# Tail values over four slabs, four warm-up matmuls, a last norm with tokens on partitions, and stores in five parts

## The edit

The four pieces of the tail's values move from slab 17 to the four retention value steps; the turned retention values get places of their own, since the attention's values must live longer. The warm-up runs four matmuls instead of six. The first squares rotate through three PSUM places instead of two, and the first root comes ahead of a weight split in ScalarE's order. The last norm's sums are taken with tokens on partitions (two columns), root and reciprocal work on those, and two diagonal matrices spread the result over all partitions with two matmuls. The last residual and square run in two halves, the gain of chunk 7 comes after the root, three idle matmuls stand between the steps, and the products and stores go in five parts.

```diff
-OUT_PARTS = [(0, 3), (3, 6), (6, 8)]
+OUT_PARTS = [(0, 1), (1, 3), (3, 5), (5, 7), (7, 8)]
-WARM_UP = 6
+WARM_UP = 4
...
-        vT2 = vT[:, :, :].rearrange("p b n -> p (b n)").rearrange("p (h n) -> p h n", h=RET_H)
+        vT2 = [s1("prob")[:, 0:3 * P], s1("prob")[:, 3 * P:], s1("qz")[:, 0:3 * P], s1("lf")]
+        diag = kpad[:, 0, 0:2 * P].rearrange("p (b n) -> p b n", b=2)
+        def first_square(m):
+            return (X[0], X[1], W[3])[m % 3][:, 0:T]
...
+            def last_gain(m, t):
+                act.activation(h[:, bass.ds(m, 1), t:], h[:, bass.ds(m, 1), t:], ACT.Copy,
+                               scale=prm[:, bass.ds(PRM_G + DC * G_LAST + m, 1)]).then_inc(gain_done, 1)
             def residual_tail(p, m, b, n, t):
                 act.wait_ge(acc_done, 8 * p + m - 1)
+                if isinstance(p, int) and p in FINAL and isinstance(m, int) and m == DC - 1:
+                    act.wait_ge(last_half, 1)
+                    act.activation(sq[:, b, t:t + P], h[:, m, t:t + P], ACT.Square).then_inc(sq_half, 1)
+                    act.wait_ge(evac_done, n)
+                    act.activation(sq[:, b, t + P:], h[:, m, t + P:], ACT.Square).then_inc(sq_ready, 1)
+                    return
...
-                if m >= 2:
-                    act.wait_ge(acc_done, m - 1)
-                act.activation(X[m % 2][:, 0:T], h[:, m, :], ACT.Square).then_inc(sq_ready, 1)
+                if m >= 3:
+                    act.wait_ge(acc_done, m - 2)
+                act.activation(first_square(m), h[:, m, :], ACT.Square).then_inc(sq_ready, 1)
...
+                if s == 2:
+                    act.wait_ge(eps_set, 3)
+                    sqrt_stat(0)
                 if s:
                     hi_ahead(s // 4, s % 4, K8A, K8A)
                 if s == 2:
-                    act.wait_ge(eps_set, 3)
-                    sqrt_stat(0)
...
-            sqrt_stat(FINAL[0], T_B)
+            act.wait_ge(stat_mm, FINAL[0] + 1)
+            act.activation(tok[:, :], X[3][:, 0:2], ACT.Sqrt, scale=1.0 / D, bias=eps[:, 0:1]).then_inc(root_ready, 1)
+            act.wait_ge(sq_half, 1)
+            act.wait_ge(sq_ready, 8 * FINAL[0] + 8)
+            last_gain(DC - 1, T_B)
...
+            def last_residual(bank, n, coef):
+                dve.wait_ge(mm_done, n)
+                for b, (done, k) in enumerate(((last_half, 1), (evac_done, 2))):
+                    own = h[:, DC - 1, T_B + P * b:T_B + P * b + P]
+                    dve.scalar_tensor_tensor(own, W[bank][:, T_B + P * b:T_B + P * b + P], coef, own, ALU.mult,
+                                             ALU.add).then_inc(done, k)
...
-            norm_factor(FINAL[0], T_B)
-            dve.wait_ge(r_ready, FINAL[0] + 1)
+            dve.wait_ge(root_ready, 1)
+            dve.reciprocal(tok[:, :], tok[:, :]).then_inc(tok_ready, 1)
+            dve.wait_ge(tok_ready, 1)
+            for b in range(2):
+                dve.tensor_scalar(diag[:, b, :], ident, tok[:, b:b + 1], None, ALU.mult).then_inc(diag_ready, 1)
+            dve.wait_ge(rep_mm, 1)
             for a, e in OUT_PARTS:
                 dve.wait_ge(gain_done, e)
-                factor = rinv[:, META:T].rearrange("p (k n) -> p k n", k=1).to_broadcast([P, e - a, SEQ])
+                factor = X[2][:, 0:SEQ].rearrange("p (k n) -> p k n", k=1).to_broadcast([P, e - a, SEQ])
...
+            def keep_warm(n):
+                for _ in range(n):
+                    mm(X[0][:, 0:T], vT[:, 0, 0:P], vT[:, 0, 0:T], True)
-            def last_stat(p, t):
+            def last_stat(p):
                 pe.wait_ge(acc_done, 8 * p + 7)
-                pe.matmul(X[3][:, t:T], ones, acc[:, t:], start=True, stop=False, skip_group_check=True)
+                for b in range(2):
+                    mm(X[3][:, b:b + 1], acc[:, T_B + P * b:T_B + P * b + P], ones[:, 0:1], b == 0)
+                keep_warm(1)
+                pe.wait_ge(sq_half, 1)
+                mm(X[3][:, 0:1], sq[:, 1, T_B:T_B + P], ones[:, 0:1], False)
                 pe.wait_ge(sq_ready, 8 * p + 8)
-                pe.matmul(X[3][:, t:T], ones, sq[:, 1, t:], start=False, stop=True, skip_group_check=True).then_inc(stat_mm, 1)
+                mm(X[3][:, 1:2], sq[:, 1, T_B + P:], ones[:, 0:1], False).then_inc(stat_mm, 1)
+                keep_warm(2)
+                for b in range(2):
+                    pe.wait_ge(diag_ready, b + 1)
+                    ins = mm(X[2][:, P * b:P * b + P], ones, diag[:, b, :], b == 0)
+                ins.then_inc(rep_mm, 1)
...
-            def tail_values(k):
-                c = k - 3
-                if c == 0:
-                    pe.wait_ge(ft_ready, FOX_PAIRS + 1)
-                if c >= 0:
-                    w = 2 * (T - 2 * P)
-                    for b in range(3):
...
+            def tail_values(c):
+                w = 2 * (T - 2 * P)
+                for b in range(3):
...
             def ret_values(hd):
...
+                tail_values(hd)
                 for b in range(3):
...
-                            between=tail_values if s == FOX_AT[TAIL] + 3 else None)
...
+            pe.wait_ge(fo_lo, FOX_PAIRS + 2)
```

More of the change, by code:

```diff
@@ L203, in build @@
         eps = sb("eps", [P, 3])
+        tok = sb("tok", [P, 2])
         acc = sb("acc", [P, T])
@@ L306, in build @@
             sem(x) for x in ("sig_ready", "mix_ready", "mix_hi", "mix_lo"))
-        gain_done, out_ready, out_sent = sem("gain_done"), sem("out_ready"), sem("out_sent")
+        gain_done, last_half, sq_half, root_ready, tok_ready, diag_ready, rep_mm, out_ready, out_sent = (
+            sem(x) for x in ("gain_done", "last_half", "sq_half", "root_ready", "tok_ready", "diag_ready", "rep_mm",
+                             "out_ready", "out_sent"))
         block = ctx.enter_context(nc.Block())
@@ L524, in residual_tail @@
                 if isinstance(p, int) and p in FINAL:
-                    act.activation(h[:, bass.ds(m, 1), t:], h[:, bass.ds(m, 1), t:], ACT.Copy,
-                                   scale=prm[:, bass.ds(PRM_G + DC * G_LAST + m, 1)]).then_inc(gain_done, 1)
+                    last_gain(m, t)
                 else:
@@ L686, in ret_vT @@
                     act.wait_ge(rs_ready, 3 * hd + 2)
-                act.activation(vT2[:, hd, :], X[2][:, 0:3 * P], ACT.Copy).then_inc(rt_ready, 1)
+                act.activation(vT2[hd], X[2][:, 0:3 * P], ACT.Copy).then_inc(rt_ready, 1)
             def ret_square(hd):
@@ L730, in _ @@
                         ret_decay(2 * (s - RET_S + 1) + k)
-                if s == FOX_AT[TAIL] + 3:
-                    fox_hi(TAIL)
                 if s == RET_S + 1:
@@ L736, in _ @@
                     ret_square(s - RET_V - 1)
+                if s == RET_V + RET_H:
+                    fox_hi(TAIL)
                 if s > RET_SUM:
@@ L900, in add_square @@
                     dve.wait_ge(acc_done, 8 * p + m)
-                src = X[b][:, 0:T] if isinstance(p, int) and p == 0 else sq[:, b, t:]
+                src = first_square(m) if isinstance(p, int) and p == 0 else sq[:, b, t:]
                 dve.tensor_tensor(acc[:, t:], acc[:, t:], src, ALU.add).then_inc(acc_done, 1)
@@ L1029, in group @@
                         if j % 2 and t == T_B and p in FINAL and isinstance(i, int) and j == 3:
-                            residual(p, DC - 1, j - 1, 4 * (g + i) + j + 1, 2, coef, t)
+                            last_residual(j - 1, 4 * (g + i) + j + 1, coef)
                         elif j % 2 and t == T_B:
@@ L1256, in _ @@
                     fox_probs(FOX_AT.index(s - 2))
-                if s - 4 in FOX_AT:
+                if s - 4 in FOX_AT[:FOX_PAIRS]:
                     fox_lo(FOX_AT.index(s - 4))
+                if s == RET_V + RET_H + 1:
+                    fox_lo(TAIL)
                 if s - 1 in FOX_AT:
@@ L1690, in fox_values @@
                 ins.then_inc(fo_mm, 1)
-            def tail_values(k):
-                c = k - 3
-                if c == 0:
-                    pe.wait_ge(ft_ready, FOX_PAIRS + 1)
-                if c >= 0:
-                    w = 2 * (T - 2 * P)
-                    for b in range(3):
[L1700 to L1704, removed]
+            def tail_values(c):
+                w = 2 * (T - 2 * P)
+                for b in range(3):
+                    r = BLK[b][1] - BLK[b][0]
+                    ins = mm(X[3][:, FOX_W + w * c:FOX_W + w * c + w], vT[0:r, b, P * c:P * c + P],
+                             probT[0:r, 0, P * b + w * c:P * b + w * c + w], b == 0)
+                if c == CC - 1:
+                    ins.then_inc(fo_mm, 1)
             def fox_turn_v():
@@ L1736, in ret_scores @@
                     if i == 0 and b == 2:
-                        pe.wait_ge(fo_lo, FOX_PAIRS + 2)
+                        pe.wait_ge(fo_lo, FOX_PAIRS)
                     for part in range(2):
@@ L1751, in ret_values @@
                     pe.wait_ge(rs_ready, 6)
+                tail_values(hd)
                 for b in range(3):
```

(10 more changed lines are left out.)

## What the kernel has to compute

```python
def forgetting_attention(q, k, v, log_f, valid):
    ...
    p = jax.nn.softmax(logits, axis=-1)
    outs.append(jnp.einsum('bhqk,bkhd->bqhd', p, vf[:, :q1]))
    ...

def rms_norm(x, g):            # the first norm
    y = xf * lax.rsqrt(jnp.mean(xf * xf, axis=-1, keepdims=True) + EPS)
    return (y * g.astype(jnp.float32)).astype(x.dtype)

def second_block(...):
    for l in range(DEPTH_2):
        h = h + 0.5 * swiglu(rmsnorm(h, ffn1_norm[l]), ...)
        h = h + hybrid_mixer_2(rmsnorm(h, mix_norm[l]), ...)
        h = h + 0.5 * swiglu(rmsnorm(h, ffn2_norm[l]), ...)
    h = rmsnorm(h, final_norm)
    return h[:, N_META:]
```

## The kernel as it stood

| | before |
|---|---|
| time, median of 3 runs | 1488.77 us (1487.96 to 1489.11) |
| the profiled execution: its time, its span | 1487.87 us, 1486.1 us |
| TensorE busy | 1474.7 us, 99% |
| VectorE, ScalarE, GpSimd busy | 1035.4 us (70%), 768.4 us (52%), 499.3 us (34%) |
| chain that ended last | PE 98%, DVE 1% |
| granted TensorE clock, mean | 0.998 |

### Profiler output for the unedited kernel

One profiled execution on the slowest core, in us unless ns is written; L12 is line 12 of the kernel. 1 busy time (PEld: TensorE's weight loads), 2 busy tenths in 40 slices (PEclk: granted clock), 3 DMA queues, 4 the chain that ended last, 5 costly groups with the idle time before them and its releaser, 6 DMA issues.

```text
span 1486.1 us, 31209 instructions
## 1 busy us (share of the span) xinstructions
PE 1474.7 (99%) x11533; PEld 1433.2 (96%) x11533; DVE 1035.4 (70%) x1562; ACT 768.4 (52%) x1086; POOL 499.3 (34%) x207
## 2 busy tenths in 40 slices
PE   9999999999999999999999999999999999999997
PEld 7999999989999999999999999999999999999986
DVE  6428888758756768889765644755548888877753
ACT  6546655544544445567544544544435557644553
POOL 5542000433344404610243343444420650043453
PEclk9999999999999999999999999999999999999999
DMA  7335566654655545445555554655544445556662
GB/s 263 117 97 160 172 191 193 214 161 156 183 170 192 176 135 166 139 135 164 172 179 174 192 190 128 184 170 193 195 149 143 147 137 171 174 176 183 194 227 94
DMA packets 65820, 250.97 MB, mean 169 GB/s; under 512 B 7248, under 2 KB 8656, under 8 KB 65744
## 3 DMA queue, kind: packets, MB, share of 16 engines
q1 hardware_dynamic: 65744, 249.92, 53.9%
HBM read 248.84 MB, written 1.05 MB: 168 GB/s over the span
## 4 chain that ended last, share of the span: by engine, by line
PE 98%; DVE 1%; issue 0%; ACT 0%; DVEq 0%; ACTq 0%
PE W L1465 27%; PE W L1466 27%; PE W L1467 27%; PE W L1544 5%; PE XP L1569 3%; PE W L1543 3%; PE XQ L1569 2%; PE W L1512 1%; PE W L1513 1%; PE W L1514 1%; PE XQ L1491 0%; PE XQ L1670 0%; PE XP L1575 0%; DVE rinv L882 0%; PE XQ L1722 0%
## 5 line engine op out<-in xcount | busy, mean ns | idle before, releaser
L405 POOL TENSOR_TENSOR wlo<-raw,whi 128x1024 fp32r<-128x1024 f32 (+1 forms) x183 | 480.0, 2627 | 949.3 <-ACT whi L462 949.3
L1465 PE MATMUL W<-xh,whi 128*128 128x272 f32 (+2 forms) x2400 | 692.1, 288 | 0.0
L1467 PE MATMUL W<-xh,wlo 128*128 128x272 f32 (+2 forms) x2400 | 686.7, 286 | 0.0
L1466 PE MATMUL W<-xl,whi 128*128 128x272 f32 (+2 forms) x2400 | 685.2, 286 | 0.0
L462 ACT ACTIVATE whi<-raw 128x1024 fp32r<-128x1024 f32 (+1 forms) x437 | 481.9, 1109 | 125.1 <-PE W L1467 100.5
L1465 PEld LDWEIGHTS W<-xh,whi 128*128 128x128 f32 x2400 | 452.0, 188 | 3.9 <-issue 2.5
L1467 PEld LDWEIGHTS W<-xh,wlo 128*128 128x128 f32 x2400 | 452.1, 188 | 0.0
L1466 PEld LDWEIGHTS W<-xl,whi 128*128 128x128 f32 x2400 | 451.8, 188 | 0.3
L876 DVE TENSOR_TENSOR wlo<-raw,whi 128x1024 fp32r<-128x1024 f32 (+1 forms) x253 | 334.2, 1322 | 79.9 <-ACT whi L462 79.7
L1465 PE MATMUL W<-ax,whi 128*128 128x272 f32 (+2 forms) x838 | 240.8, 287 | 0.1
L1466 PE MATMUL W<-ax,whi 128*128 128x272 f32 (+2 forms) x838 | 240.5, 287 | 0.0
(11 more groups left out here) (250 smaller groups left out, 1224.4 us busy)
## 6 DMA issues: line engine op xcount, KB each, us to landing
raw<-in_w SPq DMA_DIRECT2D x358, 512.0 KB, 3.6
raw<-in_w SPq DMA_DIRECT2D x80, 704.0 KB, 4.1
h<-in_hT SPq DMA_DIRECT2D x4, 272.0 KB, 4.6
scr<-in_cst SPq DMA_DIRECT2D x1, 1000.0 KB, 9.4
out<-h SPq DMA_DIRECT2D x2, 384.0 KB, 2.7
raw<-in_w SPq DMA_DIRECT2D x2, 256.0 KB, 3.8
cst<-in_cst SPq DMA_DIRECT2D x1, 472.0 KB, 7.3
out<-h SPq DMA_DIRECT2D x1, 256.0 KB, 3.1
```

Source lines behind the costliest of these rows:

```text
L405: pool.tensor_tensor(wlo[:, j, 0:cols], raw[:, j, 0:cols], whi[:, j, 0:cols].bitcast(F32), ALU.subtract).then_inc(lo_ready[j], 1)
L1465: pe.matmul(out, whi[:, j, w], mh, start=start and k == 0, stop=False, skip_group_check=True)
L1466: pe.matmul(out, whi[:, j, w], ml, start=False, stop=False, skip_group_check=True)
L1467: ins = pe.matmul(out, wlo[:, j, w], mh, start=False, stop=stop and k == len(rhs) - 1, skip_group_check=True)
```

## Measured

The kernel needs nearly the same time, 0.25% less.

| | before | after |
|---|---|---|
| time, median of 20 runs each | 1488.69 us (1487.92 to 1494.81) | 1486.30 us (1485.81 to 1486.85) |
| ratio of the mean times, 95% interval | | 0.9975 (0.9966 to 0.9983) |
| lower level: runs, median | 13 runs, 1488.12 us | 20 runs, 1486.30 us |
| upper level: runs, median | 7 runs, 1493.14 us | none |
| the profiled execution: its time, its span | 1487.87 us, 1486.1 us | 1486.76 us, 1485.0 us |

By the means the change made the kernel 0.25% faster. The runs of before lie on two levels about 5 us apart with nothing between them; those of after lie on one. The means differ by 1490.10 - 1486.32 = 3.8 us: 1488.33 - 1486.32 = 2.0 us is the lower level coming down (all means), and 0.35 x 5.07 = 1.8 us is the upper level going away (7 of 20 runs, 5.07 us above the others in the mean).

What follows compares the result with a forecast made beforehand. TensorE, busy for 99% of the span, was taken to bound the kernel. The end 1.6, the tail's values 0.4 and the warm-up 0.2 us sum to 2.2 us saved, giving 1486.6 us, range 1485.1 to 1488.4.

Steps and rivals of the forecast that it cites:

- The end: Last norm, products and stores: products start 1.1 us earlier, first store leaves roughly 0.5 us sooner after that, together 1.6 us.
- The tail's values: Moved pieces at four places: only about 0.1 us of switching between kinds of matmul saved at each, 0.4 us.
- the work itself moves: Tail's values: their matmul work is done elsewhere, not removed, so only 0.4 us of switching is saved.
- the chance of 0.70 for a time within 0.2%: Whole kernel: 0.70 for a time within 0.2% of before, against 0.25 for faster and 0.05 for slower.
- The warm-up: Kernel start: two fewer warm-up matmuls, first slab near 6.75 instead of 7.12; later loads may hold back part, 0.2 us.
- The way to a slower time: Start: four warm-up matmuls leave TensorE slow through the first two slabs, some 5 us added, near 1491.5 us; slower 0.05.

## Review

### Why the prediction met the time and missed half of the gain

The main cause of the measured gain, 3.8 us between the means, has two parts of similar size. One is in every execution: the new end is worth 1.4 to 1.5 us and the shorter warm-up about 0.5. The other is TensorE's clock: behind the tail's values in slab 17 (the attention values of the last 16 queries, four pieces of three 32-column matmuls) it falls to 1.2 GHz for some 10 us in a part of the executions, which costs about 5 us each time. In the kernel before 36 of 74 runs had that cost; with the pieces moved to four slabs none had it. In the 20 runs of each kernel it makes 1.8 us of the mean. In an ordinary execution, at the full clock (the lower level of before's times), the move is worth nothing.

- **The end, forecast 1.6 us: right.** The forecast took 1.1 us from a shorter chain to the products, with a reciprocal over two columns instead of 256, and 0.5 us from an earlier first store (its steps to the products add up to 0.05 us less than it wrote, which changes nothing). The traces show 1.1 and 0.4 us. The reciprocal alone fell by 1.6 us; from its end to the products, through two diagonal matrices and two matmuls, now pass 1.1 us. The kernel before with only the new end took 1486.89 us where before's lower level was 1488.31.
- **The tail's values, forecast 0.4 us: the step that failed.** It said that only the switching between kinds of matmul would be saved and that "the work itself moves", and it put the clock in the middle of the kernel at nothing. The switching saved nothing: 3.59 us left slab 17 and 3.57 us came back at the four heads, and with this part alone the lower level stayed (1488.67 against 1488.40 us). What the step missed is the clock, 1.8 us in the mean of the 20 runs. Between 84 and 89 us the profile shows TensorE busy without a gap, but twelve of its matmuls there are of 32 columns and take mostly the time of their weight loads (0.87 us of loads beside a piece of 0.86 us). With the pieces put back into the kernel after, 6 of 12 runs took 4.7 us more, and the trace of one of them shows the granted clock at 0.50 from 88.4 to 98.6 us, right behind the last piece. With the pieces doubled all 6 runs were 9.6 to 11.2 us above the lower level of 1486.4, and the trace of one shows 0.50 for 13.6 us. With an idle matmul of 272 columns behind each piece none of 11 lay on an upper level (a twelfth run, of 1871.5 us, is unexplained); and with the pieces moved, and nothing else, none of 12. Why few columns close together let the clock fall, and why only in some executions, stays open.
- **The baseline hid it.** The forecast started from three runs and one profile, all on the lower level. With 13 of 20 runs there that is no rarity, and the chance of 0.70 for a time within 0.2% rests on it. The time, 1486.3 us for a forecast of 1486.6, came out well because it too was a lower level against a lower level, and by some luck: the 0.4 us that the switching didn't give and the 0.3 us that the warm-up gave beyond its forecast nearly cancel. The ratio of the means, 0.9975, holds the upper level as well, and with it the change is beyond 0.2%.
- **The warm-up, forecast 0.2 us: the size was off.** The forecast took its floor from the moment when the first slab's weights are split, 6.63 us, and from one start in which the clock rose early. With six matmuls the first slab started between 7.12 and 8.42 us in four traces, with four between 6.64 and 7.30 us in four others; only the start at 6.64 us waited for that split, 0.50 us. With six put back into the kernel after the time was about 0.5 us longer.
- **The way to a slower time named the right thing in the wrong place.** It feared a clock that stays low through the first two slabs after a short warm-up, at 5 us. No run shows that: the 20 runs of after lie within 1.1 us. A cost of 5 us by the clock was in the kernel before, 80 us further on, and the change removed it; that the two sizes agree is chance.

The Trainium skill, in "TensorE: Matmul & The Clock Gate", section "HAM oscillation — how this bites in real kernels", names idle gaps of TensorE, there waits for DMA, as what drops the clock. This case differs, and the measurement decides: in the trace that shows the fall TensorE has no wait in slab 17 (its busy time is 4.40 of the 4.40 us ahead of it), and 6 of 12 runs of that kernel lay on the upper level. The same page says in Part 1 that the moment of the rise varies from run to run of one kernel; the traces, one each of four kernels with six warm-up matmuls, fit that, with these six taking between 4.71 and 5.81 us.

### What to carry to other kernels

Look at all the times before pricing a change against their median: two levels with a gap of some us mean that something falls in or out of place in single executions, and a profile shows only the one it took. A TensorE that the profile shows busy all the time isn't thereby kept at its full clock (0.50 for 10.2 us here): where matmuls of few columns stand close together, try to spread them among wider ones, or to put a wide idle matmul between, and read the granted clock in an execution of the upper level. Don't read a difference of half a microsecond at the start from one pair of traces, since six warm-up matmuls took 4.71 us in one trace and 5.81 us in another.

### What the runs showed of the hardware

- The granted clock fell while the profile shows TensorE busy throughout: to 0.50 from 88.4 to 98.6 us behind twelve matmuls of 32 columns, and with each piece doubled from 90.0 to 103.6 us, behind the third of the four pieces. The same instructions in an execution of the kernel before kept 1.00. What sets which executions fall isn't settled; with twice as many small matmuls all 6 of 6 runs took 9.6 us more or longer.
- One fall of 10.2 us costs about 4.7 to 5.1 us here, about half of its length; one of 13.6 us cost about 6.1 us, estimated from its trace.
- The stores moved 310 to 400 GB/s while they ran (slices of about 0.2 us), in the traces of before and after alike. Splitting 1.05 MB into five instead of three let the first leave 0.45 us after the products' start instead of 0.99, and the end of the span came only 0.4 us nearer: between the first, small store and the next nothing moved for about 0.2 us.
